# Hybrid encoder layer: earlier row tables, shifted decay exponentials, and a compact intra matrix in the delta scan

### What does this kernel compute?

```python
g = jnp.cumsum(g.reshape(*lead, n, CHUNK), axis=-1)
decay = jnp.exp(jnp.where(incl, g[..., :, None] - g[..., None, :], -jnp.inf))
lower = jnp.where(strict, jnp.einsum('...id,...jd->...ij', k_beta, k) * decay, 0.0)
t_mat = lower + jnp.eye(CHUNK, dtype=lower.dtype)
...
intra = jnp.einsum('...id,...jd->...ij', q, k) * decay

def step(state, inp):
    qc, kc, uc, wc, ac, dc = inp          # ac is intra of the chunk
    v_new = uc - jnp.einsum('...cd,...de->...ce', wc, state)
    o = jnp.einsum('...cd,...de->...ce', qc, state) + jnp.einsum('...ij,...je->...ie', ac, v_new)
    state = state * dc[..., None, None] + jnp.einsum('...cd,...ce->...de', kc, v_new)
    return state, o
```

### What does the change do?

The row table `GR` of a chunk is sent one step earlier (in unit b3 of the step before, still into one buffer). ScalarE's `decay` moves from unit z2 to b3 and its `norm_rs` from b3 to b2, and ScalarE takes every unit four half steps behind the table, where it was two. The intra matrix is stored as `IN`, 128x64 for each head, written by one VectorE instruction instead of two, and applied by eight 64x64 tile products instead of four 128x128 ones, ahead of the products with the state.

```diff
--- before.py
+++ after.py
@@ -1017,7 +1017,7 @@
         X5 = T("X5", [128, 4, 64], F32)
         NI5 = T("NI5", [128, 4, 64], F32)
         Fbd = T("Fbd", [128, 4, 128], BF16)
-        Ibd = [T("Ibd%d" % i, [128, 4, 128], BF16) for i in range(3)]
+        IN = [T("IN%d" % i, [128, 4, 64], BF16) for i in range(3)]
         zt = T("zt", [128, 4, 128], BF16)
         vn = T("vn", [128, 4, 128], BF16)
         St = T("St", [128, 2, 4, 128], F32)
@@ -1118,6 +1118,7 @@
             load_eg(0)
             load_kv(1)
             load_gr(1)
+            load_gr(2)
             for s in range(-1, NCH + 2):
                 for u in UNITS:
                     if s >= 0:
@@ -1125,8 +1126,8 @@
                             load_eg(s + 1)
                         if u == "z4" and s + 2 < NCH:
                             load_bq(s + 2)
-                        if u == "z2" and s + 2 < NCH:
-                            load_gr(s + 2)
+                        if u == "b3" and s + 3 < NCH:
+                            load_gr(s + 3)
                         if u == "z3" and s + 2 < NCH:
                             load_kv(s + 2)
                         if u == "b4" and s - 2 >= H:
@@ -1184,7 +1185,7 @@
                     pe.wait_ge(v_st, 2 * (cc - 2))
                 elif cc >= 1:
                     pe.wait_ge(v_a0, 2 * cc)
-                    pe.wait_ge(v_in, 2 * cc)
+                    pe.wait_ge(v_in, cc)
                 for h in range(4):
                     for p in range(2):
                         i = pe.matmul(ZQ[half(p), h], BQ[cc % 3][:, p, 4 + h, :], BQ[cc % 3][:, p, h:h + 5:4, :], start=True, stop=True)
@@ -1199,7 +1200,7 @@
             def z1(cc):
                 if cc + 2 < NCH:
                     pe.wait_ge(v_a0, 2 * (cc + 3))
-                    pe.wait_ge(v_in, 2 * (cc + 3))
+                    pe.wait_ge(v_in, cc + 3)
                 pe.wait_ge(g_kq, 2 * cc + 1)
                 pe.wait_ge(v_sb, 2 * cc)
                 pe.wait_ge(v_st, 2 * cc)
@@ -1229,11 +1230,12 @@
             def z5(cc):
                 pe.wait_ge(v_vn, cc + 1)
                 pe.wait_ge(g_kq, 2 * cc + 2)
-                for p in range(2):
-                    for h in range(4):
-                        pe.matmul(Z[half(p), h], qg[cc % 2][:, h, half(p)], Sb[cc % 2][:, way(cc, p), h], start=(h == 0), stop=False)
                 for h in range(4):
-                    i = pe.matmul(Z[:, h], Ibd[cc % 3][:, h], vn[:, h], start=False, stop=(h == 3))
+                    for p in range(2):
+                        pe.matmul(Z[half(p), h], IN[cc % 3][half(p), h], vn[half(p), h], start=(h == 0), stop=False)
+                for h in range(4):
+                    for p in range(2):
+                        i = pe.matmul(Z[half(p), h], qg[cc % 2][:, h, half(p)], Sb[cc % 2][:, way(cc, p), h], start=False, stop=(h == 3))
                 i.then_inc(p_z5, 1)
 
             def z3(cc):
@@ -1311,8 +1313,7 @@
                 dve.scalar_tensor_tensor(out=MT[:, :, 1], in0=ZQ[:, :, 1], scalar=-1.0, in1=EB[:],
                                          op0=ALU.mult, op1=ALU.mult).then_inc(v_a0, 1)
                 dve.wait_ge(e_i, cc + 1)
-                for p in range(2):
-                    dve.tensor_tensor(Ibd[cc % 3][half(p), :, half(p)], ZQ[half(p), :, 0], EI[half(p)], ALU.mult).then_inc(v_in, 1)
+                dve.tensor_tensor(IN[cc % 3][:], ZQ[:, :, 0], EI[:], ALU.mult).then_inc(v_in, 1)
 
             def with_eye(cc):
                 dve.wait_ge(v_a0, 2 * (cc + 1))
@@ -1414,7 +1415,7 @@
             def decay(cc):
                 act.wait_ge(g_t, 4 * (cc + 1))
                 if cc >= 1:
-                    act.wait_ge(v_in, 2 * cc)
+                    act.wait_ge(v_in, cc)
                     act.wait_ge(g_ea, cc)
                 act.activation(out=EI[:], in_=tE[:], func=AF.Exp).then_inc(e_i, 1)
                 act.activation(out=EB[:], in_=tB[:], func=AF.Exp).then_inc(e_b, 1)
@@ -1432,9 +1433,9 @@
                 for u in UNITS:
                     if s == -1 and u == "b1":
                         decay(0)
-                    if u == "z2" and s < NCH - 2:
+                    if u == "b3" and s < NCH - 2:
                         decay(s + 2)
-                    if u == "b3" and s - 2 >= H:
+                    if u == "b2" and s - 2 >= H:
                         norm_rs(s - 2)
                     yield
 
@@ -1613,7 +1614,7 @@
                 act.wait_ge(a_s, hh + 1)
                 w = blocks[hh // HB][2] * 128
                 act.activation(out=pT[hh % NP][:, 0:w], in_=ps[:, hh % 4, 0:w], func=AF.Exp, scale=SCALE).then_inc(a_p, 1)
-                for k in range(due[hh - 2]):
+                for k in range(due[hh - 4]):
                     next(delta, None)
             for _ in delta:
                 pass
@@ -1624,8 +1625,6 @@
             i.then_inc(a_one, 1)
             dve.memset(Sp[:], 0.0)
             dve.memset(Sb[0][:], 0.0)
-            for i in range(3):
-                dve.memset(Ibd[i][:], 0.0)
             dve.memset(Fbd[:], 0.0).then_inc(a_one, 1)
             dve.wait_ge(a_one, 2)
             delta = delta_dve()
```

### What did one profiled run look like?

The page is one execution under the profiler, slowest core; times in us unless marked ns, Lnnn a source line. Parts: engine busy times, 40 slices in busy tenths (PEclk is TensorE's granted clock), DMA queues, the critical chain, the costliest instruction groups (busy, mean ns, idle before and its releaser), DMA issues. The chain is left out here.

```text
span 2866.9 us, 94978 instructions; the slowest of 8 cores (2811.9 to 2866.9 us)
## 1 busy us (share of the span) xinstructions
PE 2523.1 (88%) x34974; PEld 1695.5 (59%) x34974; DVE 1644.6 (57%) x2708; ACT 1728.7 (60%) x4086; POOL 1104.0 (39%) x1098
## 2 busy tenths in 40 slices
PE   5897999999998788888888888898987898897998
PEld 2453444654443566676777676677766677674544
DVE  4796777337775245555556555556655566563454
ACT  4685888333443666676677665677766777672222
POOL 6788554040000334443444444345444444430000
PEclk9999999999999889999999999999999999998999
DMA  7654344351134422322323232323322223227983
GB/s 213 185 162 100 80 85 78 87 177 65 67 94 105 86 41 56 80 56 58 84 55 91 48 57 56 50 61 64 63 57 61 58 54 63 57 67 221 296 268 131
DMA packets 319198, 275.27 MB, mean 96 GB/s; under 512 B 162816, under 2 KB 282640, under 8 KB 318496
## 3 DMA queue, kind: packets, MB, share of 16 engines
q1 hardware_dynamic: 304752, 216.12, 32.5%
q0 software_dynamic: 14000, 53.07, 5.6%
HBM read 189.02 MB, written 80.08 MB: 94 GB/s over the span
## 5 line engine op out<-in xcount | busy, mean ns | idle before, releaser
L1615 ACT ACTIVATE sb_pT<-ps 128x384 bf16<-128x384 f32 (+1 forms) x2752 | 1098.5, 509 | 357.8 <-PE ps L1585 355.0
L1585 PE MATMUL ps<-sb_qt,sb_arena 128*128 128x384 bf16 (+1 forms) x2752 | 917.8, 334 | 199.8 <-ACT sb_pT L1615 176.7
L1602 PE MATMUL ps<-sb_arena,sb_pT 128*128 128x129 bf16 x8192 | 935.2, 224 | 15.2 <-issue 14.4
L1602 PEld LDWEIGHTS ps<-sb_arena,sb_pT 128*128 128x128 bf16 x8192 | 707.4, 100 | 212.8 <-issue 46.3
L1585 PEld LDWEIGHTS ps<-sb_qt,sb_arena 128*128 128x128 bf16 x2752 | 273.7, 99 | 225.7 <-issue 204.1
L1447 POOL TENSOR_TENSOR sb_tE<-sb_GR,sb_GC 128x256 f32<-128x256 f32 x64 | 41.1, 643 | 825.0 <-DMA sb_GR<-gr_s 825.0
L1286 DVE TENSOR_TENSOR sb_NI<-ps,sb_msk 128x256 f32<-128x256 f32 x192 | 81.5, 424 | 455.4 <-PE ps L1146 454.3
L784 PE MATMUL ps<-sb_hT,sb_wbf 128*128 128x512 bf16 x1024 | 237.5, 379 | 1.9 <-DVE sb_fst L941 1.9
L716 PE MATMUL ps<-sb_hT,sb_wbf 128*128 128x512 bf16 x768 | 185.7, 386 | 16.5 <-PEq L104 11.6
L1146 PE MATMUL ps<-sb_W 64*64 64x64 f32 x7168 | 176.7, 238 | 6.1 <-issue 6.0
L1287 DVE COPY sb_W<-ps 128x768 f32<-128x768 f32 x192 | 181.8, 947 | 0.0
(11 more groups left out here) (227 smaller groups left out, 4367.6 us busy)
## 6 DMA issues: line engine op xcount, KB each, us to landing
sb_xt<-x SPq DMA_DIRECT2D x64, 512.0 KB, 5.3
sb_arena<-w_in POOLq DMA_DIRECT2D x10, 2048.0 KB, 11.6
szT_s<-sb_fst SPq DMA_DIRECT2D x128, 128.0 KB, 1.8
sb_BQ<-qk_s SPq DMA_DIRECT2D x128, 128.0 KB, 4.7
sb_GR<-gr_s SPq DMA_DIRECT2D x128, 128.0 KB, 4.9
sb_KV<-kv_s SPq DMA_DIRECT2D x128, 128.0 KB, 3.0
sb_EG<-eg_s SPq DMA_DIRECT2D x128, 128.0 KB, 4.7
sb_sz<-szT_s SPq DMA_DIRECT2D x32, 512.0 KB, 8.7
```

The costliest lines, as they stand in the source:

```text
L1585: pe.matmul(ps[:, hh % 4, 0:w * 128], kT[g][:, n * 128:(n + 1) * 128], qt[b % 2][:, 0:w * 128], start=True, stop=True).then_inc(a_s, 1)
L1602: i = pe.matmul(acc(a), pT[hh % NP][:, hs(a)], vp[g][:, kt, 0:129], start=(kt == 0 and a == 0), stop=(kt == NT - 1 and a == w - 1))
L1615: act.activation(out=pT[hh % NP][:, 0:w], in_=ps[:, hh % 4, 0:w], func=AF.Exp, scale=SCALE).then_inc(a_p, 1)
```

### How fast was the old version?

| what | value |
|---|---|
| time, median of 3 runs | 2930.59 us (2848.18 to 3061.24) |
| the profiled execution's own time | 2868.47 us |
| span of its slowest core (core 1) | 2866.9 us |
| spans of the 8 cores | 2811.9 to 2866.9 us |
| TensorE matmul busy | 2523.1 us (88%) |
| ScalarE busy | 1728.7 us (60%) |
| VectorE busy | 1644.6 us (57%) |
| GpSimd busy | 1104.0 us (39%) |
| mean granted TensorE clock, core 1 | 0.951 of full speed |

### What happened to the run time?

Faster: a run takes 6.8% less time than it did.

| what | before | after |
|---|---|---|
| median of 4 runs each | 2898.17 us | 2670.11 us |
| the profiled execution's own time | 2868.47 us | 2677.28 us |
| span of its slowest core | 2866.9 us (core 1) | 2675.7 us (core 6) |
| TensorE matmul busy | 2523.1 us | 2464.9 us |
| span less TensorE busy | 343.8 us | 210.8 us |

The ratio after to before is 0.932, with a 95% interval of 0.923 to 0.942.

What follows compares the result with a forecast made beforehand. The prediction took TensorE as the limit in the common stage, though with gaps (busy 175.58 of 200 us). From the profiled 2868 us it took 140 for waits and 20 for the clock, giving 2708; it predicted 2710, range 2640 to 2800 us.

Steps and rivals of the forecast that it cites:

- The wait of ScalarE vanishes: Common stage, ScalarE before its decay exponential: its 154.5 us of waiting for GpSimd should vanish with the table sent a step ahead.
- TensorE gets 130 to 150 us of its 160.8 back: Common stage, TensorE's waits for pT: 130 to 150 of 160.8 us regained, the rest returning as short waits for VectorE's products.
- The clock gives 10 to 40 us more: TensorE's granted clock, 0.95 in the common stage against 1.00 where gapless: fewer gaps may give 10 to 40 us more.
- The exponentials beside a burst come free: ScalarE four half steps behind: two exponentials, some 0.4 us each, fall beside a TensorE burst, when no scores are to take.
- The compact matrix is worth nothing: Intra matrix: halves VectorE's 0.86 us, which nobody waits for; eight small products cost about what four large did; no effect.
- The way to the other side: ScalarE's wait becomes one as long on VectorE, small products add TensorE time: about 2890 us; chances 0.08 within 2%, 0.02 slower.

### Why was the prediction right, and which term was mis-sized?

The prediction was 2710 us in a range of 2640 to 2800, and the median was 2670.11 us. The main cause of the outcome is the one that it named: the row table came too late, ScalarE stood before its decay exponentials for GpSimd, which stood for the table, and TensorE then found no `pT`. With the earlier table alone the kernel took 0.938 (0.928 to 0.949) of the time before, against 0.932 (0.923 to 0.942) with the whole change, and TensorE's waits for `pT` fell from 176.7 us to 10.8. The forecast came out 40 us high, mostly because the clock's share of the gain was put too low.

Point by point:

- **The wait of ScalarE vanishes.** I said that the 154.5 us in the stage should go; they fell to 7.3 us. Right.
- **TensorE gets 130 to 150 us of its 160.8 back.** The wait for `pT` fell by 153.2 us between 900 and 2400 us (160.8 to 7.6), a little more than said, and by 169.1 over the whole run. Over the whole run TensorE's time outside matmuls fell from 343.8 to 210.8 us, by 133.0, since some came back as gaps charged to issue, 32.7 us before the products with the values (14.4 before) and 24.4 before the scan's small products (10.1 before). The prediction had the rest return as waits for VectorE's products. This small step missed: what the rows between 900 and 2400 us charge to VectorE is 6.6 us before and 8.1 us after. What the gaps charged to issue are is open.
- **The clock gives 10 to 40 us more; I put 20 into the sum.** Fewer gaps were to lift the granted clock and so shorten TensorE's own work. This is the term that was mis-sized. TensorE's busy time fell from 2523.1 to 2464.9 us, by 58.2, though it had 256 more products to do. (The means over all eight cores fell by 58.9, from 2516.8 to 2457.9.) Busy time times mean granted clock is 2399 us before and 2411 after, so by this estimate the work at full clock didn't shrink and the whole of the fall is the clock's. With 133.0 that makes the 191.2 us by which the span fell (2866.9 to 2675.7), where my sum had 160. I had read the gain off two clock levels averaged over 200 us; the cost of a stall shows in the few microseconds behind it. In the kernel before, windows of 5 us of core 1 (stretch, length, busy us of each engine, PE clock, DMA share, GB/s):

```profile
1505.00:1510.00 5.00, 3.40 (x44) 2.63 (x44) 2.91 (x5) 2.15 (x6) 3.52 (x5) 1.00 0.22 32
1510.00:1515.00 5.00, 4.27 (x105) 3.51 (x106) 1.79 (x4) 3.85 (x11) 5.00 (x7) 1.00 0.67 132
...
1575.00:1580.00 5.00, 0.72 (x9) 0.42 (x6) 0.69 (x1) 0.32 (x1) 3.11 (x5) 0.78 0.52 130
1580.00:1585.00 5.00, 4.08 (x85) 3.33 (x86) 0.57 (x2) 2.68 (x8) 5.00 (x7) 0.54 0.11 35
1585.00:1590.00 5.00, 5.00 (x115) 4.17 (x112) 2.93 (x5) 4.32 (x11) 1.96 (x2) 1.00 0.03 3
```

  and the instructions behind the long stall:

```profile
1580.92 0.48 PE L1585 MATMUL ps<-sb_qt,sb_arena 128*128 128x384 bf16 x1 [5.21 <-ACT sb_pT L1615]
...
1582.30 1.13 PE L1146 MATMUL ps<-sb_W 64*64 64x64 f32 x32
```

  The wait of 5.21 us ends at 1580.92. The granted clock is 0.78 in the stretch in which it began and 0.54 in the one in which it ended, near the lower level of 1.2 GHz (full speed is 2.4 GHz); a score product takes 0.48 us instead of 0.33, and the 32 products of a burst take 1.13 us instead of 0.69. After the wait of 2.31 us at 1510.73 it stays at 1.00. A long stall is thus paid twice, by its length and by slow work behind it.
- **The exponentials beside a burst come free.** Running ScalarE four half steps behind was to put its two exponentials beside a burst of TensorE. In the trace they lie there: they start without a wait, with the next score product on time. What that is worth is not settled. Without ScalarE's shift the change took 0.944 (0.939 to 0.948) of the time before instead of 0.932 (0.923 to 0.942), and these intervals overlap. The shift alone, with the table late, made the kernel slower, 1.022 (1.009 to 1.035), with ScalarE waiting 265.4 us for GpSimd instead of 169.6.
- **The compact matrix is worth nothing.** The matrix compacted alone gave 2882.16 and 2887.38 us beside 2850.38 to 2881.54 of the kernel before, and table and shift without it 2667.51 us, as the whole change. It brought no gain, as predicted; a cost of some 0.9% (1.009) by itself is neither shown nor ruled out by two executions.
- **The way to the other side**, that the wait would only be exchanged for one on VectorE and the time end at about 2890 us, didn't happen: ScalarE's wait for VectorE's `IN` ahead of `EI` is 0.5 us, once.

What I hadn't seen is why the table was late. It wasn't its one buffer, for which SyncE waited 3.4 us in all, nor its landing (median 4.9 us). SyncE issues in program order and stood 740.9 us ahead of attention's query loads, with the table behind them. With the table's place left alone, and only attention's load and store moved from half steps 3 and 6 of a block to 20 and 23, ScalarE's wait fell to 8.6 us, TensorE's to 14.0, and the time to 2719.46 us (0.949 of the 2865.7 of before). The change places the send more than one step of the scan earlier, and a step is 43 half steps on average (2752 / 64), more than a whole attention block of 32. In its trace the time from the send to ScalarE's turn is 23.0 to 42.2 us from the fourth table on, where it was 3.6 to 18.2 us in the kernel before.

On the clock, the Trainium skill, page "TensorE: Matmul & The Clock Gate", section "What's actually happening", says that the default state is throttled and that activity releases the throttle. These traces agree: the granted clock was 0.54 in the stretch in which a wait of 5.21 us ended, and 1.00 in the following one, in which TensorE was busy throughout (5.00 of 5.00 us).

### What carries over to other kernels?

When an engine waits for a load, look at what stands ahead of that load in its issuer's queue before giving it another buffer: here unrelated transfers that waited for TensorE to reach a block held it up, at some phases of the two loops and not at others. GpSimd's idle time behind the load did no harm until ScalarE's turn fell into it (445.7 us of it were left in a kernel of 0.949 of the time), so move the load ahead of its queue neighbours first, and bring the consumer forward only after that. In pricing a stall of TensorE, add the slow work behind it, read in windows of a few microseconds: here 58 us on top of 133 us of idle time.

### What did the runs show of the hardware?

Stalls of TensorE of similar origin had different costs: behind one of 2.31 us the clock stayed at 1.00, behind one of 5.21 us it was 0.54. One of 5.92 us that ended at 1486.27 us was followed by the same slow work: 0.48 us for a score product and 1.13 us for the burst of 32. Over all kernels (slowest core of each profile) those with under 15 us of waits for `pT` part clearly from those with over 170, while within either kind the busy time spreads by about 40 us without following the waits:

| kernel | waits for `pT`, us | TensorE busy, us | clock |
|---|---|---|---|
| whole change | 7.6 | 2464.9 | 0.978 |
| whole change without ScalarE's part | 8.4 | 2498.3 | 0.971 |
| table early alone | 10.8 | 2474.1 | 0.980 |
| table early and ScalarE's part | 11.4 | 2471.0 | 0.972 |
| only attention's places in the queue moved | 14.0 | 2503.5 | 0.967 |
| compact matrix alone | 173.1 | 2564.2 | 0.933 |
| before | 176.7 | 2523.1 | 0.951 |
| ScalarE's part alone | 230.1 | 2562.7 | 0.928 |

The decay exponential `EI` took a median of 508 ns in the kernel after and 417 ns before, with the same shape. The longer time comes only with the early table and ScalarE's shift together: 508 ns in both kernels that have both, 438 ns in the two with the early table and no shift and in the one with attention's places in the queue moved, 416 ns with the shift alone and 417 ns with the compact matrix alone. Why it does is not shown.

Eight products of 64x64 tiles with 128 moving columns, the two of a head in different quarters of the array, spanned 0.40 us on TensorE, as did four of 128x128.
